# Latent attention: the order of copies, exponents, squares and output halves on three engines

### What is the reference?

```python
def mla_qkv(h, w_down, q_lora_norm, kv_lora_norm, w_uq, w_ukv, q_norm, k_norm, rope, want_q):
    c_q, c_kv, k_pe = jnp.split(h @ w_down, [MLA_Q_RANK, MLA_Q_RANK + MLA_KV_RANK], axis=-1)
    kv = (rmsnorm(c_kv, kv_lora_norm) @ w_ukv).reshape(B, L, MLA_HEADS, MLA_NOPE + MLA_V)
    k_nope, v = kv[..., :MLA_NOPE], kv[..., MLA_NOPE:]
    k_nope = rmsnorm(k_nope, k_norm[:MLA_NOPE])
    k_pe = rmsnorm(k_pe, k_norm[MLA_NOPE:])[:, :, None, :]
    ...   # rotation of k_pe; q from rmsnorm(c_q) @ w_uq, normed and rotated the same way

def block_softmax_attention(q, k, v):     # blocks of 128 queries
    def one(qblk):
        s = jnp.einsum('bqhd,bkhd->bhqk', qblk, k).astype(jnp.float32) * scale
        p = jax.nn.softmax(s, axis=-1).astype(v.dtype)
        return jnp.einsum('bhqk,bkhv->bqhv', p, v)

def mla_mixer(...):
    o = block_softmax_attention(q, jnp.concatenate([kc, k], axis=1), jnp.concatenate([vc, v], axis=1))
    out = o.reshape(B, L, MLA_HEADS * MLA_V) @ w_out
```

### What does the change do?

On ScalarE the copies of a step's transposes go ahead of the exponents of the next step, and a norm's closing exponent and squares in the first two slots go behind those copies. In step 12, which has no filler, the second head's transposes use banks 6 and 7. On VectorE the copies of values in the first slot go ahead of the maxima, and the second slot's work goes ahead of the scaling. Before the first step the squares are issued two norms ahead and the value tiles move one place back. The output halves move from steps 13 to 15 to steps 13 to 16, with the last one behind all steps.

```diff
@@ -2300,11 +2300,19 @@
                     nc.scalar.wait_ge(pe_done, at(("ms", after_ms[i])))
                 nc.scalar.activation(sq[i], src[i], ACT.Square).then_inc(act_done, mark("act", ("sq", key, i)))
 
-        def lmean_act(key):
-            item, after_ms, after_r = LN[key]
+        def lmean_ln_act(key):
+            (key, src, sq, dst, mean, gains, shifts, r), after_ms, after_r = LN[key]
+            k, n = r.shape
             if after_r:
                 nc.scalar.wait_ge(dve_done, at(("scaled", after_r, len(LN[after_r][0][1]) - 1)))
-            rstd_act([item], 0)
+            nc.scalar.wait_ge(pe_done, at(("ms", key)))
+            nc.scalar.activation(r, bank_of(("ms", key))[0:k, 0:n], ACT.Ln, bias=eps[0:k, :]).then_inc(
+                act_done, mark("act", ("ln", key), ("free", ("ms", key))))
+
+        def lmean_exp_act(key):
+            r = LN[key][0][7]
+            nc.scalar.wait_ge(act_done, at(("ln", key)))
+            nc.scalar.activation(r, r, ACT.Exp, scale=-0.5).then_inc(act_done, mark("act", ("rstd", key)))
 
         def lmean_dve(key):
             norm_dve([LN[key][0]])
@@ -2425,10 +2433,16 @@
                 nc.scalar.wait_ge(pe_done, at(("uk", g, a)))
                 nc.scalar.copy(K4[:, 2 * (g % 2) + e, t0:t0 + tn], bank_of(("uk", g, a))[:, 0:tn]).then_inc(
                     act_done, mark("act", ("free", ("uk", g, a)), ("made", ("k", g, e, t0))))
-            elif what == "sq":
+            elif what == "mean":
+                lmean_ln_act(a)
+
+        def unit_late_act(unit):
+
+            what, a = unit
+            if what == "sq":
                 lsq_act(a)
             elif what == "mean":
-                lmean_act(a)
+                lmean_exp_act(a)
 
         def unit_dve(g, unit):
             what, a = unit
@@ -2457,12 +2471,15 @@
             normed = [("ckv", 0), ("ckv", CTX), ("kpe", 0), ("kpe", CTX), ("q", 0, 0), ("q", 0, 1), ("qp", 0),
                       ("k", 0, 0, 0), ("k", 0, 0, CTX), ("k", 0, 1, 0), ("k", 0, 1, CTX)]
             beside = [("uq", 0), ("uq", 1), ("uqr", 0), ("uk", (0, 0)), ("uk", (0, 1)), ("uk", (1, 0)), ("uk", (1, 1)),
-                      ("uv", 0), ("uv", 1), ("uv", 2), ("uv", 3)]
-            for key, b in zip(normed, beside):
-                u += [("sq", key), b, ("mean", key)]
+                      ("uv", 0), ("uv", 1), ("uv", 2)]
+            u += [("sq", key) for key in normed[:2]]
+            for i, key in enumerate(normed):
+                u += beside[i:i + 1]
+                u += [("sq", later) for later in normed[i + 2:i + 3]]
+                u.append(("mean", key))
                 if key == ("qp", 0):
                     u.append(("rot", 1))
-            return u + [("uv", 4), ("uv", 5), ("rot", 0)]
+            return u + [("uv", 3), ("uv", 4), ("uv", 5), ("rot", 0)]
 
         def latent_fill(g):
 
@@ -2479,8 +2496,12 @@
             g, qt = s // 4, s % 4
             if g < 3:
                 return g + 1, latent_fill(g + 1)[3 * qt:3 * qt + 3]
-            outs = {13: [[0], [1], [2]], 14: [[3], [4], [5]], 15: [[6], [7], []]}.get(s, [[], [], []])
+            outs = {13: [[0], [1], [2]], 14: [[3], [4], []], 15: [[], [5], []], 16: [[], [6], []]}.get(s, [[], [], []])
             return 3, [[("out", n) for n in slot] for slot in outs]
+
+        def turn_bank(i, e, c):
+
+            return 6 + c if (i, e) == (11, 1) else 4 + c
 
         MLA_N = 16
 
@@ -2514,7 +2535,7 @@
         def mturn_pe(i, e):
             nc.tensor.wait_ge(dve_done, at(("mp", i)))
             for c in range(2):
-                out = take(("mT", i, e, c), 4 + c)
+                out = take(("mT", i, e, c), turn_bank(i, e, c))
                 for k in range(3):
                     m = nc.tensor.transpose(out[:, 128 * k:128 * k + 128],
                                             MP[:, i % 2, e, 384 * c + 128 * k:384 * c + 128 * k + 128], mat("ident"))
@@ -2558,7 +2579,7 @@
                 nc.scalar.wait_ge(pe_done, at(("mpv", i - 1)))
             for c in range(2):
                 nc.scalar.wait_ge(pe_done, at(("mT", i, e, c)))
-                nc.scalar.copy(MPT[:, e, 384 * c:384 * c + 384], ps[:, 4 + c, 0:384]).then_inc(
+                nc.scalar.copy(MPT[:, e, 384 * c:384 * c + 384], ps[:, turn_bank(i, e, c), 0:384]).then_inc(
                     act_done, mark("act", ("mpt", i, e), ("free", ("mT", i, e, c))))
 
         def mo_act(i):
@@ -2588,24 +2609,26 @@
                     unit_pe(g, unit)
                 if s:
                     mpv_pe(s - 1)
+            unit_pe(3, ("out", 7))
 
         def latent_act():
             for unit in latent_first_units():
                 unit_act(0, unit)
+                unit_late_act(unit)
             for s in range(MLA_N + 1):
                 g, slots = latent_slots(s)
-                for unit in slots[0]:
-                    unit_act(g, unit)
+                for e in range(2):
+                    for unit in slots[e]:
+                        unit_act(g, unit)
+                    if s:
+                        mpt_act(s - 1, e)
+                    for unit in slots[e]:
+                        unit_late_act(unit)
                 if s < MLA_N:
                     mexp_act(s)
-                if s:
-                    mpt_act(s - 1, 0)
-                for unit in slots[1]:
-                    unit_act(g, unit)
-                if s:
-                    mpt_act(s - 1, 1)
                 for unit in slots[2]:
                     unit_act(g, unit)
+                    unit_late_act(unit)
                 if s:
                     mo_act(s - 1)
 
@@ -2614,14 +2637,21 @@
                 unit_dve(0, unit)
             for s in range(MLA_N + 1):
                 g, slots = latent_slots(s)
+                for unit in slots[0]:
+                    if unit[0] == "uv":
+                        unit_dve(g, unit)
                 if s < MLA_N:
                     mmax_dve(s)
                 for unit in slots[0]:
+                    if unit[0] != "uv":
+                        unit_dve(g, unit)
+                for unit in slots[1]:
                     unit_dve(g, unit)
                 if s < MLA_N:
                     mnorm_dve(s)
-                for unit in slots[1] + slots[2]:
+                for unit in slots[2]:
                     unit_dve(g, unit)
+            unit_dve(3, ("out", 7))
```

### What does the profiler show before the change?

How to read it: one execution, slowest core, us unless ns; L and a number is a source line. 1 busy time by engine, 2 the same in 40 slices (tenths; PEclk the granted TensorE clock), 3 DMA queues, 4 the chain that set the end, 5 groups by cost and what they waited for, 6 DMA issues and landing times.

```text
span 3931.6 us, 48734 instructions
## 1 busy us (share of the span) xinstructions
PE 3754.8 (96%) x19696; PEld 2926.1 (74%) x19696; DVE 2064.6 (53%) x3222; ACT 1441.7 (37%) x2374; POOL 86.9 (2%) x135
## 2 busy tenths in 40 slices
PE   7998999999989899999999999999999999999999
PEld 6776888888855557887666677688876666877887
DVE  4553454455543326556886544634478765355444
ACT  4322332222344424334244453522234445443222
POOL 0000000000000000000010000000010000000000
PEclk9999999999999999999999999999999999999999
DMA  6321434233210012332322133233332222323331
GB/s 211 102 76 54 147 105 129 92 113 102 71 44 20 25 57 78 99 98 92 109 89 75 38 98 100 70 107 97 92 111 78 76 65 75 108 75 89 98 98 59
DMA packets 395692, 346.16 MB, mean 88 GB/s; under 512 B 12048, under 2 KB 357648, under 8 KB 395344
## 3 DMA queue, kind: packets, MB, share of 16 engines
q1 hardware_dynamic: 388512, 321.71, 26.9%
q0 software_dynamic: 6960, 21.34, 1.9%
HBM read 330.96 MB, written 2.10 MB: 85 GB/s over the span
## 4 chain that ended last, share of the span: by engine, by line
PE 77%; DVE 10%; ACT 5%; issue 2%; POOL 0%; ACTq 0%; DVEq 0%
PE ps L456 49%; PE ps L467 5%; PE ps L469 4%; PE ps L468 4%; DVE WL L418 2%; ACT WH L410 1%; PE ps L2529 1%; PE ps L2507 1%; PE ps L2116 1%; PE ps L2129 1%; DVE arena_m L2774 1%; PE ps L689 1%; PE ps L3212 1%; PE ps L3213 1%; PE ps L3214 1%
## 5 line engine op out<-in xcount | busy, mean ns | idle before, releaser
L418 DVE TENSOR_TENSOR WL<-ring,WH 128x2048 fp32r<-128x2048 f32 (+4 forms) x245 | 498.2, 2033 | 357.2 <-ACT WH L410 356.7
L410 ACT CAST WH<-ring 128x2048 fp32r<-128x2048 f32 (+4 forms) x245 | 415.5, 1696 | 434.1 <-PE ps L456 319.0
L456 PE MATMUL ps<-MH,WH 128*128 128x512 f32 x976 | 381.5, 391 | 10.4 <-DVE WL L418 10.4
L456 PE MATMUL ps<-ML,WH 128*128 128x512 f32 x976 | 381.1, 390 | 0.0
L456 PE MATMUL ps<-MH,WL 128*128 128x512 f32 x976 | 381.1, 390 | 0.0
L456 PE MATMUL ps<-IH,WH 128*128 128x512 f32 (+1 forms) x892 | 330.5, 371 | 7.6 <-DVE modv L838 3.2
L456 PE MATMUL ps<-IL,WH 128*128 128x512 f32 (+1 forms) x892 | 327.0, 367 | 0.0
L456 PE MATMUL ps<-IH,WL 128*128 128x512 f32 (+1 forms) x892 | 326.3, 366 | 0.0
L467 PE MATMUL ps<-MH,WH 128*128 128x512 f32 x768 | 322.2, 420 | 0.0
L469 PE MATMUL ps<-MH,WL 128*128 128x512 f32 x768 | 302.2, 393 | 0.0
L468 PE MATMUL ps<-ML,WH 128*128 128x512 f32 x768 | 300.9, 392 | 0.0
(11 more groups left out here) (350 smaller groups left out, 6936.2 us busy)
## 6 DMA issues: line engine op xcount, KB each, us to landing
ring<-in_w_in SPq DMA_DIRECT2D x62, 1024.0 KB, 5.1
ring<-in_w_ada SPq DMA_DIRECT2D x48, 1024.0 KB, 8.0
ring<-in_ffn_w_up SPq DMA_DIRECT2D x88, 512.0 KB, 5.1
ring<-in_w_gu SPq DMA_DIRECT2D x88, 512.0 KB, 5.1
ring<-in_ffn_w_down SPq DMA_DIRECT2D x28, 768.0 KB, 4.7
ring<-in_w_down SPq DMA_DIRECT2D x28, 768.0 KB, 4.4
ring<-in_gla_w_in SPq DMA_DIRECT2D x24, 512.0 KB, 4.1
arena_m<-arena_m POOLq DMA_DIRECT2D x72, 128.0 KB, 2.9
```

The source lines that it names most:

```text
L410: nc.scalar.copy(split_slot(key, WH), raw_slot(key)).then_inc(act_done, mark("act", ("rounded", k)))
L418: nc.vector.tensor_tensor(split_slot(key, WL), raw_slot(key), split_slot(key, WH).bitcast(F32), ALU.subtract).then_inc(dve_done, mark("dve ...
L456: m = nc.tensor.matmul(out, l, r, start=(i == 0), stop=(i == len(pairs) - 1))
```

### How long did it take before?

| | |
|---|---|
| time, median of 3 runs (lowest to highest) | 3934.52 us (3933.97 to 3936.5) |
| span of the profiled execution | 3931.6 us |
| TensorE (PE) busy, share of the span | 3754.8 us, 96% |
| VectorE (DVE) busy | 2064.6 us, 53% |
| ScalarE (ACT) busy | 1441.7 us, 37% |
| the attention steps, first scores to last values | 1171.95 to 1452.13 us |
| PE busy from 1122 to 1475 us, of 353 us | 318.2 us |

### What was expected?

TensorE, with its in-order queue, was taken as the bound, its idle time as what can be won. The terms 13 + 1.5 + 3.5 + 1.5 - 1.5 = 18 us gave 3916.5 us, range 3909 to 3926.

### Faster or slower?

New time over old: 0.9944, so faster.

The changed kernel takes 3914.78 us (median of 4 runs, 3913.27 to 3916.17) against 3935.48 us for the kernel before on the same chip (median of 4 runs, 3933.97 to 3936.5): 20.7 us less, a ratio of 0.9944 with a 95% interval of 0.9933 to 0.9956.

The account below looks back on a forecast made before the run.

Parts of the forecast that it names:

- sum of 18 us: Whole kernel: 13 + 1.5 + 3.5 + 1.5 - 1.5 = 18 us won, giving 3916.5 us.
- 13 of the 15.8 us: Attention steps: copies placed before the exponents end 13 of 15.8 us that the second head's transposes wait for ScalarE.
- the slow stretch behind its idle time: Step without filler: value products of 4.08 us in a slower clock stretch; with the idle gone, 1.5 us won.
- The squares were counted as 3.5 us: Norms: squares two norms ahead remove 5.7 us of mean products' waits; 3.5 counted, ScalarE being nearly as loaded as TensorE.
- The first scores were left at their price: First scores: they still wait 2.3 us for the rotation, so no gain was counted.
- 1.5 us were set aside: Steps: exponents end later and next scores need their banks; 1.5 us lost where late norm work stands before the exponents.
- The way to slower that the forecast feared most: 16 steps: uncovered exponents make scores wait 1.9 us each, 30 us lost, about 3945 us; slower by over 0.2%: chance 0.03.
- counted as 1.5 us: Steps: values ahead of maxima on VectorE and the output half behind the last step give 1.5 us together.
- The value products' own wait for copies: Steps: the value products' wait of 3.8 us for copies stays or grows a little.

### Why was the prediction right, and where its terms were off?

The main cause of the measured 20.7 us is that TensorE stopped waiting for ScalarE in two places. With the transposes' copies ahead of the next step's exponents, and VectorE's order changed to suit, steps 1 to 12 of the attention took 178.29 us instead of 190.95, 12.7 less. With the squares issued two norms ahead the key norms before step 0 took 20.39 us instead of 28.18, 7.8 less. With ScalarE's order put back alone the changed kernel took 3929.16 us, 14.4 more; the squares alone made the kernel before 7.3 us faster.

The forecast of 3916.5 us met 3914.78, with both causes named. That it came so close is in part luck. Its sum of 18 us stands beside 22.0 in the traces' stretches, and inside it larger errors cancel: the squares, with the first scores behind them, gave 9.4 us where 3.5 were counted, and in the steps more waits for ScalarE went than were counted, while 7.9 us of new waits for VectorE's copies, which stood in no term, took much of that back.

- That copies ahead of the exponents would end 13 of the 15.8 us in which the transposes waited for ScalarE's copies was right, and a little low: all 11 waits went. In step 12, which has no filler, the forecast that the slow stretch behind its idle time would go too was right: the value products there fell from 4.08 to 2.92 us, 1.2 us where 1.5 were counted.
- The squares were counted as 3.5 us because ScalarE was held to be nearly as loaded as TensorE. This term was less than half of what it measured. ScalarE was busy for 15.0 of the 20.4 us of this stretch, TensorE for 18.2, and no wait for squares was left. The eight recorded waits came to 5.7 us but the stretch lost 7.8, since each wait also breaks the overlap of the products around it: the first of them cost 0.24 us more than its recorded 0.82, and eight times 0.24 is 1.9. After the change one mean product is recorded from 1144.60 for 1.02 us and the next product starts at 1145.46, before that end. The Trainium skill, "Perfetto Trace Analysis", section "Tensor Engine Instruction (MATMUL, LD_WEIGHTS)", says that the end of a matmul in the trace is estimated from its size and a delay of the memory that it reads, and not observed; these overlapping rows agree.
- The first scores were left at their price because their 2.3 us wait for the rotation would stay. It stayed, at 2.2 us, but the clock behind it did not fall: with the squares alone the first step took 15.00 us against 16.64. The 1.6 us gained was in no term.
- For exponents that end later 1.5 us were set aside, as a wait of the next scores. Between the squares alone and the full change step 0 rose from 15.00 to 15.88 us, with one wait of 0.7 us for the exponents. The way to slower that the forecast feared most, scores that wait 1.9 us for the exponents in each of 16 steps, did not come. What the late exponents cost came by another path, the next one.
- The new place of the value copies on VectorE, together with the output half behind the last step, was counted as 1.5 us. Here the forecast was furthest off: with VectorE's order put back alone the changed kernel took 3928.20 us, 13.4 more. It missed that the late exponents delay VectorE's scaling, and that value copies queued behind the scaling then hold their banks. One slot still had them there: TensorE's waits for value copies were 10.1 us, all in steps 2, 6 and 10, where the kernel before had 2.2 in all. With that slot's copies ahead of the scaling as well they were 2.2 again, steps 1 to 11 were 10.2 us shorter, and the kernel took 3900.67 us. That VectorE takes its queue in order is what makes this cost: a value product whose recorded end was 1204.96 waited 2.95 us for a copy that needs 0.42. The Trainium skill, "Perfetto Trace Analysis", section "Tensor Engine Instruction (MATMUL, LD_WEIGHTS)", says that the queues of ScalarE and VectorE are strictly first in, first out; the 2.95 us agree.
- The value products' own wait for copies fell from 3.8 to 2.5 us instead of staying, and from step 13 on, where the output halves have new places, 0.8 us went.

### What carries over to other kernels?

Where one engine serves two others in order, a change of its order is half a change. The kernel before with the squares alone took 3927.95 us. With the squares and ScalarE's new order but not VectorE's the kernel took 3928.20, with VectorE's but not ScalarE's 3929.16, and only with both 3914.78. In steps 1 to 11 the recorded waits of TensorE were 17.1 us with neither new order, 23.3 and 22.5 with one, and 11.8 with both; the steps took 177.05, 187.33, 185.94 and 169.65 us, in which the slower clock of the two traces in the middle has a share too. When a producer is put later, follow its result through the next engine's queue and look for short copies behind it that hold a buffer someone else needs. Price idle gaps of TensorE above their recorded length, here 7.8 us for 5.7.

### What did the runs show of the hardware?

TensorE's slow stretches moved between kernels with the same waits: steps 10 and 11 ran at a granted clock of 1.00 in the kernel before and at 0.90, 3.0 us longer, with only the first norms changed. A wait alone did not bring one: behind a wait of 2.3 us the first scores ran at a mean of 0.71 in the trace of the kernel before, where eight short waits had gone ahead of it, and behind one of 2.2 us at 2.4 GHz throughout in the five traces where they had not. The Trainium skill, "TensorE: Matmul & The Clock Gate", section "What's actually happening", says that there are two rates, that activity releases the slow one, and that where the change falls varies from run to run of one kernel. The trace agrees as far as the same steps in two kernels, at two different granted clocks, can show it; no two of these traces are of one kernel.
